# Value products of attention features first, two heads on column tiles, and probabilities turned two heads behind

## The diff under test

The value products have the values of one head (128 keys x 64 features) as stationary operand and the turned probabilities as moving one, so the output has features on its partitions; two heads share the steps, one on columns 0 to 63, one on 64 to 127. The turned layout is that of `catT`: the turn of the output is gone, and instead the reciprocal row sums are spread by a product with the identity (`att_rec` broadcast over 64 columns), copied to `recT`, and DVE multiplies the value products with them straight into `catT`. The turns stand two heads behind the scores, the value products of a pair at the odd steps, five and four heads behind; `Lp` and `pT` have four buffers, and `pT` and `recT` lie at other addresses.

```diff
--- before.py
+++ after.py
@@ -80,12 +80,12 @@
         o += [("U", c, q) for q in range(2) if c < NT - 1]
     o += [("kt", m, n) for n in range(2) for m in range(4)] + [("V", t) for t in range(NT)]
     o += [("mt", c) for c in range(NT)]
-    for n in range(NT * AH + 4):
+    for n in range(NT * AH + 5):
         if n < NT * AH and n % 2 == 0:
             o += [("L", n + i, c) for c in range(len(chunks(n // AH))) for i in range(2)]
-        if 1 <= n <= NT * AH:
-            o += [("T", n - 1, g) for g in range(len(groups((n - 1) // AH)))]
-        if n >= 11 and n % AH == 3:
+        if 2 <= n < NT * AH + 2:
+            o += [("T", n - 2, g) for g in range(len(groups((n - 2) // AH)))]
+        if n > AH and n % AH == 2:
             o += [("at", n // AH - 1)]
     for t in range(NT):
         o += [("mix", t, 0)]
@@ -171,8 +171,8 @@
         g_diag = at("g_diag", 60.375, [32, 32])
         gate_cols = at("gate_cols", 60.5, [P, 5, 32])
         rms_tmp = at("rms_tmp", 61.25, [P, 3, 8])
-        att_m = at("att_m", 61.5, [P, 3, 4])
-        att_bias = at("att_bias", 61.6, [P, 3])
+        att_m = at("att_m", 61.5, [P, 4, 4])
+        att_bias = at("att_bias", 61.5625, [P, 4])
         att_sum = at("att_sum", 61.65, [P, 2, 8])
         att_rec = at("att_rec", 61.75, [P, 8])
         pick = at("pick", 62.82, [P, 7, 6])
@@ -216,9 +216,9 @@
         mC = at("mC", X + 46.3, [P, 4, MD + 1])
         w_m = at("w_m", X + 66, [P, 2, 4, MD])
 
-        Lp = at("Lp", X + 32, [P, 3, S])
-        pT = at("pT", X + 44, [P, 2, NT, P])
-        ao = at("ao", X + 134.5, [P, 512])
+        Lp = at("Lp", X + 32, [P, 4, S])
+        pT = at("pT", X + 102, [P, 4, NT, P])
+        recT = at("recT", X + 134.5, [P, 4, P])
         w_ukv = at("w_ukv", X, [P, 2, 512])
         w_m = at("w_m", X + 4, [P, 2, 4, MD])
 
@@ -361,8 +361,8 @@
             sem("gate_exp"), sem("wv_done"), sem("c_decayed"), sem("x_part"), sem("h_written"))
         mvar_done, mroot, mnorm_in, mnormed, mout = (
             sem("mvar_done"), sem("mroot"), sem("mnorm_in"), sem("mnormed"), sem("mout"))
-        att_shift, p_ready, o_full, o_copied, att_step = (
-            sem("att_shift"), sem("p_ready"), sem("o_full"), sem("o_copied"), sem("att_step"))
+        att_shift, p_ready, o_full, o_copied, rec_done = (
+            sem("att_shift"), sem("p_ready"), sem("o_full"), sem("o_copied"), sem("rec_done"))
         ln_step, ln_var, ln_root, h1_done = sem("ln_step"), sem("ln_var"), sem("ln_root"), sem("h1_done")
         bd_zero, eps_set = sem("bd_zero"), sem("eps_set")
         rt_step, rt_diff, rt_exp, picks_done, items_done, table_done = (
@@ -719,14 +719,10 @@
                     ins = pe.transpose(b[:, h * P:(h + 1) * P], zs[:, c, h, :], ident)
                 closes(ins, ("mt", c))
 
-            def wide(h):
-
-                return min(h + 2, AH) * AD
-
             for n in range(2):
                 for m in range(4):
                     copied(pe, ("kt", m, n))
-            for n in range(NT * AH + 4):
+            for n in range(NT * AH + 5):
                 if n < NT * AH and n % 2 == 0:
                     t, h = divmod(n, AH)
                     for c, (k0, k1) in enumerate(chunks(t)):
@@ -735,35 +731,39 @@
                             b = opened(("L", n + i, c))
                             closes(pe.matmul(b[:, 0:k1 - k0], qaT[lo:lo + AD, h // 2, t * P:(t + 1) * P],
                                              KTr[lo:lo + AD, h // 2, k0:k1], start=True, stop=True), ("L", n + i, c))
-                if 1 <= n <= NT * AH:
-                    pe.wait_ge(p_ready, n)
-                    for g, (j0, j1) in enumerate(groups((n - 1) // AH)):
-                        b = opened(("T", n - 1, g))
+                if 2 <= n < NT * AH + 2:
+                    pe.wait_ge(p_ready, n - 1)
+                    for g, (j0, j1) in enumerate(groups((n - 2) // AH)):
+                        b = opened(("T", n - 2, g))
                         for j in range(j0, j1):
                             ins = pe.transpose(b[:, (j - j0) * P:(j - j0 + 1) * P],
-                                               Lp[:, (n - 1) % 3, j * P:(j + 1) * P], ident)
-                        closes(ins, ("T", n - 1, g))
-                if 2 <= n < NT * AH + 2:
-                    t, h = divmod(n - 2, AH)
+                                               Lp[:, (n - 2) % 4, j * P:(j + 1) * P], ident)
+                        closes(ins, ("T", n - 2, g))
+                if n > AH and n % AH == 2:
+                    t = n // AH - 1
+                    b = opened(("at", t))
+                    pe.wait_ge(rec_done, t + 1)
+                    for h in range(AH):
+                        lo, m = AD * (h % 2), h // 2
+                        ins = pe.matmul(b[lo:lo + AD, m * P:(m + 1) * P], att_rec[:, h:h + 1].to_broadcast([P, AD]), ident,
+                                        start=True, stop=True)
+                    closes(ins, ("at", t))
+                if 5 <= n < NT * AH + 4 and n % 2:
+                    t, h = divmod(n - 5, AH)
                     if h == 0:
                         copied(pe, ("V", t))
                         if t:
                             pe.wait_ge(o_copied, t)
-                    for g in range(len(groups(t))):
-                        copied(pe, ("T", n - 2, g))
+                    for i in range(2):
+                        for g in range(len(groups(t))):
+                            copied(pe, ("T", n - 5 + i, g))
                     for j in range(t + 1):
-                        ins = pe.matmul(ps[NB][:, h * AD:wide(h)], pT[:, (n - 2) % 2, j, :],
-                                        Vn[:, j, h * AD:wide(h)], start=j == 0, stop=j == t)
-                    if h == AH - 1:
+                        for i in range(2):
+                            ins = pe.matmul(ps[NB][AD * i:AD * i + AD, h // 2 * P:(h // 2 + 1) * P],
+                                            Vn[:, j, (h + i) * AD:(h + i + 1) * AD], pT[:, (n - 5 + i) % 4, j, :],
+                                            start=j == 0, stop=j == t)
+                    if h == AH - 2:
                         ins.then_inc(o_full, 1)
-                if n >= 11 and n % AH == 3:
-                    t = n // AH - 1
-                    b = opened(("at", t))
-                    pe.wait_ge(o_copied, t + 1)
-                    for j in range(4):
-                        ins = pe.transpose(b[:, j * P:(j + 1) * P], ao[:, j * P:(j + 1) * P], ident)
-                    closes(ins, ("at", t))
-
 
             def mix(t, n):
                 w = slab_ready(6 + n)
@@ -815,8 +815,8 @@
                 closes(pe.matmul(b[:, :], GT[:, t * P:(t + 1) * P], bdown[:, n * 512:(n + 1) * 512],
                                  start=True, stop=True), ("bd", t, n))
 
+            pe.wait_ge(o_copied, NT)
             for t in range(NT):
-                copied(pe, ("at", t))
                 copied(pe, ("mt", t))
             for t in range(NT):
                 mix(t, 0)
@@ -1098,22 +1098,24 @@
                 for h in range(MH):
                     act.activation(vaug[:, c, h, 0:MD], vaug[:, c, h, 0:MD], ACT.Identity,
                                    scale=m_rstd[:, c, h:h + 1], bias=m_nmr[:, c, h:h + 1]).then_inc(mnormed, 1)
-            for n in range(NT * AH + 4):
+            for n in range(NT * AH + 5):
                 if n < NT * AH:
                     t, h = divmod(n, AH)
                     act.wait_ge(att_shift, n + 1)
-                    act.activation(Lp[:, n % 3, 0:P * (t + 1)], Lp[:, n % 3, 0:P * (t + 1)], ACT.Exp,
-                                   scale=2.0 ** -(h + 1), bias=att_bias[:, n % 3:n % 3 + 1],
+                    act.activation(Lp[:, n % 4, 0:P * (t + 1)], Lp[:, n % 4, 0:P * (t + 1)], ACT.Exp,
+                                   scale=2.0 ** -(h + 1), bias=att_bias[:, n % 4:n % 4 + 1],
                                    accum_out=att_sum[:, t % 2, h:h + 1]).then_inc(p_ready, 1)
-                if 1 <= n <= NT * AH:
-                    j0, j1 = groups((n - 1) // AH)[0]
-                    b = filled(act, ("T", n - 1, 0))
-                    copy_out(("T", n - 1, 0), pT[:, (n - 1) % 2, j0:j1, :],
+                if 2 <= n < NT * AH + 2:
+                    j0, j1 = groups((n - 2) // AH)[0]
+                    b = filled(act, ("T", n - 2, 0))
+                    copy_out(("T", n - 2, 0), pT[:, (n - 2) % 4, j0:j1, :],
                              b[:, 0:(j1 - j0) * P].rearrange("p (j q) -> p j q", q=P))
-                if n >= 11 and n % AH == 3:
+                if n > AH and n % AH == 2:
                     t = n // AH - 1
                     b = filled(act, ("at", t))
-                    copy_out(("at", t), catT[:, 0:4, t * P:(t + 1) * P], b[:, :].rearrange("p (j q) -> p j q", q=P))
+                    if t:
+                        act.wait_ge(o_copied, t)
+                    copy_out(("at", t), recT[:, :, :], b[:, :].rearrange("p (j q) -> p j q", q=P))
 
```

(39 more changed lines are left out.)

## What the kernel has to compute

```python
logits = jnp.einsum('bthr,btkr->bthk', q_b, c_sel).astype(jnp.float32)
dist = jnp.abs(qpos[None, :, None] - top_i).astype(jnp.float32)
logits = logits - slopes[None, None, :, None] * dist[:, :, None, :]
logits = jnp.where(valid[:, :, None, :], logits, -jnp.inf)
p = jax.nn.softmax(logits, axis=-1).astype(c_sel.dtype)
return jnp.einsum('bthk,btkr->bthr', p, c_sel)
...
o = jnp.einsum('bshr,hrd->bshd', o_lat, w_uv)
...
mix = jnp.concatenate([a_out, m_out], axis=-1) @ w_out[l]
```

## Where the time went without the edit

| | us |
|---|---|
| median of three runs | 2352.89 |
| profiled execution, its own time | 2354.07 |
| its span | 2352.3 |
| TensorE matmul busy in the span | 2243.4 (95%) |
| DVE busy | 1712.5 (73%) |
| ScalarE busy | 1341.7 (57%) |
| attention: first score product to first product of the output projection | 467.1 to 633.6 |

### Profiler output for the unedited kernel

How to read it: one execution, slowest core, us unless ns; L and a number is a source line. 1 busy time by engine, 2 the same in 40 slices (tenths; PEclk the granted TensorE clock), 3 DMA queues, 4 the chain that set the end, 5 groups by cost and what they waited for, 6 DMA issues and landing times.

```text
span 2352.3 us, 35229 instructions
## 1 busy us (share of the span) xinstructions
PE 2243.4 (95%) x10483; PEld 1658.5 (71%) x10484; DVE 1712.5 (73%) x2828; ACT 1341.7 (57%) x1785; POOL 359.4 (15%) x231
## 2 busy tenths in 40 slices
PE   8999998889999999999999999999999999999992
PEld 3544446667755678877787877878787787887872
DVE  0387794745445667778978799787979979778797
ACT  0368723555312555656766577566757757556575
POOL 0000941200020210101201031021103103101030
PEclk9999998989999999999999999999999999999996
DMA  4100002000322967688988799797979979768795
GB/s 179 72 5 36 1 0 92 1 1 1 135 79 99 279 212 233 229 307 291 339 300 303 238 328 370 230 324 236 373 232 335 365 231 343 284 230 307 231 335 216
DMA packets 83741, 494.13 MB, mean 210 GB/s; under 512 B 13342, under 2 KB 14622, under 8 KB 32580
## 3 DMA queue, kind: packets, MB, share of 16 engines
q1 hardware_dynamic: 69408, 451.24, 52.3%
q0 software_dynamic: 12592, 38.82, 6.8%
q10 hardware_dynamic: 1686, 3.38, 0.4%
HBM read 462.97 MB, written 38.01 MB: 213 GB/s over the span
## 4 chain that ended last, share of the span: by engine, by line
PE 76%; DVE 9%; issue 8%; ACT 5%; DVEq 1%; DMA 1%; ACTq 0%; POOL 0%; POOLq 0%; SPq 0%
PE ps L912 10%; PE ps L910 10%; PE ps L911 10%; PE ps L581 6%; PE ps L907 6%; PE ps L908 6%; PE ps L592 5%; PE ps L772 5%; DVE wlo L1630 3%; ACT whi L1158 2%; PE ps L755 2%; PE ps L920 2%; PE ps L736 2%; PE ps L875 1%; PE ps L743 1%
## 5 line engine op out<-in xcount | busy, mean ns | idle before, releaser
L1630 DVE TENSOR_TENSOR wlo<-raw,whi 128x2048 fp32r<-128x2048 f32 x388 | 886.1, 2288 | 244.5 <-ACT whi L1158 207.8
L1158 ACT ACTIVATE whi<-raw 128x2048 fp32r<-128x2048 f32 x388 | 743.2, 1916 | 327.4 <-PE ps L912 326.2
L911 PE MATMUL ps<-wlo,xhi 128*128 128x512 f32 x1024 | 398.8, 389 | 0.0
L912 PE MATMUL ps<-whi,xlo 128*128 128x512 f32 x1024 | 398.8, 389 | 0.0
L910 PE MATMUL ps<-whi,xhi 128*128 128x512 f32 x1024 | 398.7, 389 | 0.0
L1963 POOL DMA_INDIRECT acc<-ysb,idx_cur x45 | 87.5, 1945 | 959.5 <-DVE ysb L1797 584.4
L912 PEld LDWEIGHTS ps<-whi,xlo 128*128 128x128 f32 x1024 | 192.3, 188 | 40.3
L911 PEld LDWEIGHTS ps<-wlo,xhi 128*128 128x128 f32 x1024 | 192.2, 188 | 40.1
L910 PEld LDWEIGHTS ps<-whi,xhi 128*128 128x128 f32 x1024 | 192.3, 188 | 38.9
L910 PE MATMUL ps<-whi,hhi 128*128 128x512 f32 x512 | 206.5, 403 | 0.0
L912 PE MATMUL ps<-whi,hlo 128*128 128x512 f32 x512 | 200.4, 391 | 0.0
(11 more groups left out here) (340 smaller groups left out, 3346.9 us busy)
## 6 DMA issues: line engine op xcount, KB each, us to landing
raw<-in_w_gu SPq DMA_DIRECT2D x260, 1024.0 KB, 6.8
raw<-in_w_dn SPq DMA_DIRECT2D x128, 1024.0 KB, 5.6
raw<-in_w_out SPq DMA_DIRECT2D x2, 2048.0 KB, 12.5
h1all<-in_x SPq DMA_DIRECT2D x4, 1024.0 KB, 8.5
hext<-h1all SPq DMA_DIRECT2D x8, 512.0 KB, 3.1
acc<-h1all SPq DMA_DIRECT2D x8, 512.0 KB, 3.8
fin<-acc SPq DMA_DIRECT2D x4, 1024.0 KB, 8.3
out<-fin SPq DMA_DIRECT2D x8, 512.0 KB, 2.6
```

The source lines that it names most:

```text
L911: pe.matmul(bank_ap, hi, wlo[slot][:, col, :], start=False, stop=False)
L912: return pe.matmul(bank_ap, lo, whi[slot][:, col, :], start=False, stop=stop)
L1158: act.activation(whi[j % 2][:, 4 * g:4 * g + 4, :], raw[:, (j + 2) % 3, 4 * g:4 * g + 4, :], ACT.Copy)\
L1630: dve.tensor_tensor(wlo[j % 2][:, s, :], raw[:, (j + 2) % 3, s, :], whi[j % 2][:, s, :].bitcast(f32), ALU.subtract).then_inc(lo_done, 1)
```

## Expected

TensorE bounds the later query tiles, latency the earlier ones. Some 42 us from pairs, about 2 from the tail, some 3 back, and remaining waits leave about 32 us: 2320 us, range 2306 to 2343.

## On the chip

Faster: a run takes 1.5% less time than it did.

The changed kernel took 2318.61 us (median of four runs, 2315.95 to 2319.33) against 2353.18 us for the kernel before, a ratio of 0.9847 with a 95% interval of 0.9835 to 0.9859: 34.6 us less. The profiled span fell from 2352.3 to 2317.6 us. From the first score product to the first product of the output projection it is 130.7 us (466.8 to 597.5) instead of 166.5 (467.1 to 633.6). From there to the end it is 1720.1 instead of 1718.7 us, so 1.4 of the 35.8 us went again.

The account below looks back on a forecast made before the run.

Parts of the forecast that it names:

- The late tiles: Last query tile: TensorE-bound pair of heads loses about 1.7 of 3.6 us of value products, from 7.4 to 5.7 us.
- The fourth tile: Fourth query tile: latency-bound pair falls from 4.6 to perhaps 3.1 us, with ScalarE's 2.8 us what is left.
- The sum: Attention: each of 32 pairs loses 1.0 to 1.7 us, some 42 in all; with other terms and waits, about 32.
- the tail: End of attention: no turning of the output after the last product and a copy less, about 2 us more saved.
- the spread reciprocals: Attention: the turned reciprocals are fp32 products and cost some 3 us back.
- The cut of some 9 us: Attention: DVE's 4.9 us a pair is near the new 5.7 and waits remain, so about 32 us counted on.
- Nothing later shields the gain: After attention: the output projection follows at once on TensorE, so the gain of about 32 us is not hidden.
- what the order is worth without overlap: Attention: if column tiles do not overlap, late tiles keep their time and order gives some 10 us: 2343 us.
- The way to slower: Value products: 576 records with open weight loads add 50 us, less 30 of shorter waits: 2373 us; slower 0.07.

## Review

### Why the prediction was right in its time and sum, and where it was wrong

**The cause.** The kernel became 34.6 us faster because two things happened together in the attention stage, which fell from 166.5 to 130.7 us. The new order, with the turns of the probabilities two heads behind the scores and the value products further back, took DVE and ScalarE out of TensorE's chain; and two heads' value products then ran side by side on column tiles, each on one half of the array's columns, 59 ns a record instead of 112. The two parts cannot be added. Column tiles with the turns left one head behind the scores, and the products behind the second turn, brought nothing (2360.96 against 2354.91 us): TensorE then waited 39.5 us for exponentials, 10.2 before. The order alone gave 19.8 us (2334.45 against 2354.21 us) with the value products four heads behind, and only 2.7 us (2352.21 against 2354.91) with them three behind. The changed kernel without the overlap, by letting the two heads follow each other on their tiles, took 2336.47 us, 18.4 under 2354.91. So about half of the gain is the order (18.4 to 19.8 of 34.6 us), the other half the overlap, and the overlap needs an order that keeps its products clear of the newest exponential. The split is rough: the kernel with the order alone also had the full clock in its first tiles, and the one without overlap had products at 102 ns instead of 112.

**The late tiles: right.** The prediction said that a pair of heads in the last tile is bound by TensorE and falls from 7.4 to 5.7 us, with 3.6 us of value products shrinking by 1.7. The trace has 5.71 us, and 1.90 us for the products. The forecast took the overlap from how two row tiles share the array in the scores; the run in which the two heads follow each other (102 ns a record instead of 59) confirms it.

**The fourth tile: right in size, wrong in what bounds it.** From 4.6 to about 3.1 us was forecast and 3.11 measured. ScalarE's 2.8 us were called what is left once the turns no longer wait; it is TensorE, 1.06 us of scores, 1.02 of turns and 1.02 of products with no gap between them.

**The sum: close, one term too small.** It was 42 us by pairs, 2 for the tail, 3 back for the spread reciprocals (the small products that carry the row sums' reciprocals to all features), cut to 32 for waits that would not vanish. The tail is right: from the last value product to the projection it was 2.8 us before and 0.8 after. The reciprocals were sized too small: 1.02 instead of 0.44 us in each of eight tiles is 4.6 us, not 3. One wait was not foreseen by name: the first products of a tile wait for the multiplication that empties the only output bank, 4.7 us in seven places. The cut of some 9 us was a guess that covered both, 1.6 and 4.7, with 2.7 to spare. The net stage gain was 35.8 us; without the tail and with the two costs put back, the pairs alone gave 43.1. The kernel's gain was 34.6 us, and 2320 us was forecast for 2318.61.

**"Nothing later shields the gain": right** but for 1.4 us that the rest of the kernel grew. What took them was not tried.

**The step that failed: what the order is worth without overlap.** The prediction said that without overlap the late tiles keep their time and only 10 us come from the order, a kernel at 2343 us. Measured were 2336.47 us with column tiles that do not overlap, whose pair in the last tile took 7.07 us and not the old 7.39, and 2334.45 us with the old full-array products in the new order, four heads behind. It also named only the turns' second head of delay as what frees the loop; with the products three heads behind, they still waited 7.4 us for ScalarE's copies, and the kernel took 2352.21 us. The early tiles were undervalued: with order alone tiles 0 to 4 together went from 80.4 to 58.1 us, and in the first two of them the clock differs too. Before, the granted clock was 0.50 from 472 to 486 us, 1.2 GHz, with TensorE busy for 12.78 of those 14 us; in the kernel with the order alone and the products four behind, with TensorE busy for 13.93, it was 1.00. What share of the 22.3 us is the clock's is open. The prediction priced waits and left the clock out. That the overall time still came out did not depend on this figure, as the overlap was there.

**The way to slower** was a weight load in the open for each column-tile record. It did not happen: the loads of 64 columns took 138 ns in the mean instead of 198, and ran beside products at a pace of 59 ns a record.

### What to carry to other kernels

Before making a product cheaper, look at what ends the chain: with the exponential of the newest head ahead of the last step of a pair, value products at half the price bought nothing, and with the same products placed between the two turns the kernel was 36 us faster (2324.89 against 2360.96 us; the traced attention stages differ by 32.8 us). Count the distance through each engine that works in order, since a step that no longer waits for an exponential may wait for a copy queued behind it. For two column tiles, let neighbouring products alternate between them: swapping two loops cost 18 us here.

### What the runs showed of the hardware

- Two column tiles of 128x64 in float32, with 128 moving columns, cost 59 ns a record when neighbours alternate, 102 when they share a tile, and the full array 112. The kernel before computed 128 value columns for seven of a tile's eight heads and kept 64; the eighth of the last tile, with 64 moving columns, took 1.75 us for its 16 records (3.54 for two heads less 1.79), so the unused half cost next to nothing there.
- A change of tile shape shows in TensorE's chain. Eight turns (full array) took 1.02 us behind scores (row tiles) and 0.87 behind full-array value products in the kernel before; in the changed one, 32 value products took 1.90 us behind turns and 1.77 behind the spread reciprocals, which use the same column tiles. That is 0.13 to 0.15 us a change, and the new order has three a pair instead of two. No run varied this alone.
- The granted clock in the first 20 us of attention differed between kernels: 0.50 from 472 to 478 us in the kernel before, in the changed one and in the other experiments, 1.00 in the kernel with the order alone and the products four behind. Each has one trace, and why the changed kernel, busy for all 6.00 of those us, still ran at 0.50 stays open: its TensorE had 3.75 us busy of the 5 before them, as had the one at full clock.
- The time from the first projection product to the end, the same program in all kernels, was between 1714.9 and 1723.4 us in seven traces. That spread is not explained, and differences of a few us between single traces should not be read as an effect.
